# Earlier step inputs, an earlier half scan and shifted small products in an S5 and retention block

**Profile.** One profiled execution on the slowest core, in us unless ns is written; L12 is line 12 of the kernel. 1 busy time (PEld: TensorE's weight loads), 2 busy tenths in 40 slices (PEclk: granted clock), 3 DMA queues, 4 the chain that ended last, 5 costly groups with the idle time before them and its releaser, 6 DMA issues.

```text
span 757.8 us, 9267 instructions; the slowest of 8 cores (742.9 to 757.8 us)
## 1 busy us (share of the span) xinstructions
PE 710.4 (94%) x3522; PEld 579.4 (76%) x3522; DVE 526.4 (69%) x562; ACT 414.3 (55%) x510; POOL 128.5 (17%) x236
## 2 busy tenths in 40 slices
PE   8999999999799899999979989979988999989995
PEld 5888877888688787888858868768766887777863
DVE  4542599595498786343687796896993255979976
ACT  4564753534133553497848845636563346757764
POOL 4888880000000000110100000000411000102100
PEclk9999999999999999999999999999999999999999
DMA  8689656579269989879895947749796869999993
GB/s 258 230 266 298 238 176 204 187 221 255 86 173 300 310 266 315 284 262 301 274 342 159 303 154 217 255 165 317 206 318 238 250 202 320 335 322 340 329 329 133
DMA packets 71373, 192.06 MB, mean 253 GB/s; under 512 B 23456, under 2 KB 23584, under 8 KB 71072
## 3 DMA queue, kind: packets, MB, share of 16 engines
q1 hardware_dynamic: 62144, 162.19, 67.9%
q0 software_dynamic: 6016, 21.40, 8.8%
q10 hardware_dynamic: 3168, 7.87, 2.6%
HBM read 174.13 MB, written 17.30 MB: 253 GB/s over the span
## 4 chain that ended last, share of the span: by engine, by line
PE 60%; DVE 17%; DMA 15%; ACT 4%; issue 3%; ACTq 0%; SPq 0%; DVEq 0%; POOL 0%; POOLq 0%
PE psum L1613 18%; PE psum L1615 17%; PE psum L1614 17%; DMA raw<-in_wstream 7%; DVE rests L1198 4%; DMA raw<-in_xrow 3%; DMA more_raw<-in_wstream 2%; PE psum L1823 2%; PE psum L1845 2%; ACT heads L921 2%; DMA raw<-in_xT 2%; DMA m_ring<-m3d 1%; DVE mt L1412 1%; DVE state L1184 1%; DVE state L1300 1%
## 5 line engine op out<-in xcount | busy, mean ns | idle before, releaser
L1198 DVE TENSOR_TENSOR rests<-raw,heads 128x1024 fp32r<-128x1024 f32 x224 | 268.3, 1222 | 167.8 <-ACT heads L921 166.1
L921 ACT ACTIVATE heads<-raw 128x1024 fp32r<-128x1024 f32 x224 | 233.4, 1051 | 209.1 <-PE psum L1615 104.5
L1613 PE MATMUL psum<-heads,x_hi 128*128 128x512 f32 x360 | 145.5, 404 | 14.3 <-DVE rests L1198 12.5
L1614 PE MATMUL psum<-heads,x_lo 128*128 128x512 f32 x360 | 142.4, 395 | 0.0
L1615 PE MATMUL psum<-rests,x_hi 128*128 128x512 f32 x360 | 142.1, 395 | 0.0
L1613 PE MATMUL psum<-x_hi,heads 128*128 128x512 f32 x256 | 102.2, 399 | 3.0 <-DVE rests L1198 1.9
L1615 PE MATMUL psum<-x_lo,heads 128*128 128x512 f32 x256 | 100.5, 392 | 0.0
L1614 PE MATMUL psum<-x_hi,rests 128*128 128x512 f32 x256 | 100.5, 392 | 0.0
L1613 PEld LDWEIGHTS psum<-heads,x_hi 128*128 128x128 f32 x360 | 68.7, 191 | 33.9 <-DVE rests L1198 16.0
L1615 PEld LDWEIGHTS psum<-rests,x_hi 128*128 128x128 f32 x360 | 68.8, 191 | 14.9
L1614 PEld LDWEIGHTS psum<-heads,x_lo 128*128 128x128 f32 x360 | 68.9, 191 | 13.3
(11 more groups left out here) (242 smaller groups left out, 1023.0 us busy)
## 6 DMA issues: line engine op xcount, KB each, us to landing
raw<-in_wstream SPq DMA_DIRECT2D x208, 512.0 KB, 6.9
more_raw<-in_wstream SPq DMA_DIRECT2D x32, 512.0 KB, 18.0
raw<-in_xrow SPq DMA_DIRECT2D x28, 512.0 KB, 6.1
raw<-in_xT SPq DMA_DIRECT2D x16, 512.0 KB, 5.9
turned<-u_stage SPq DMA_DIRECT2D x16, 256.0 KB, 5.9
m2d<-m_stage ACTq DMA_DIRECT2D x8, 512.0 KB, 3.0
m3d<-m_stage POOLq DMA_DIRECT2D x8, 512.0 KB, 9.1
u_ring<-turned POOLq DMA_DIRECT2D x8, 512.0 KB, 8.5
```

The costliest lines, as they stand in the source:

```text
L921: A.activation(heads[:, n % HEADS_RING, 0:tiles, :], src[:, 0:tiles, :], ACT.Copy).then_inc(head_ready, 1)
L1198: V.tensor_tensor(rests_of[raw_place(e)][:, 0:tiles, :], src[:, 0:tiles, :], hi[:, 0:tiles, :], ALU.subtract).then_inc(rest_ready, 1)
L1613: T.matmul(bank, a_hi, b_hi, start=first, stop=False)
L1614: T.matmul(bank, a_lo, b_hi, start=False, stop=False)
```

**Old kernel.**

| what | value |
|---|---|
| time, median of 3 runs | 766.0 us (764.71 to 822.73) |
| the profiled execution's own time | 759.64 us |
| span of its slowest core | 757.8 us (cores: 742.9 to 757.8) |
| TensorE busy in matmuls | 710.4 us, 94% of the span |
| VectorE busy | 526.4 us, 69% |
| ScalarE busy | 414.3 us, 55% |
| GpSimd busy | 128.5 us, 17% |
| DMA | 192.06 MB, mean 253 GB/s |
| mean granted TensorE clock, medians of the dies | 0.978 and 0.986 |

**Task.**

```python
h    = rms_norm(x, norm_pre)
proj = h @ w_in                       # u_s, z_s, q, k, v, z_r, gl_s, gl_r
y_s  = s5_mixer(u_s, ...) * silu(z_s) # 64 groups of 16 channels, 64 complex states each
y_r  = retention(q, k, v) * silu(z_r) # chunks of 64 rows, 8 heads
m    = sigmoid(gl_s) * (y_s @ w_proj_s5) + sigmoid(gl_r) * (y_r @ w_proj_ret)
x    = x + rms_norm(m @ w_out, norm_post)
...
# s5_mixer: x_l = a * x_(l-1) + B u_l (associative scan over the rows), y = Re(C x) + D u,
# then gelu and a half-GLU with w_glu
```

**Change tried.** All eight step inputs are issued in the window jobs: the first at the third own step behind window step 39 (the last u job), the others at window steps 41 to 47 (the second k job); before, five were at window steps 43 to 47 and three among the m steps. Scan parts 0 to 3 are issued at window steps 44 to 47 instead of at m steps 2, 4, 5, 6; parts 4 to 7 and those of the carries at m steps 5, 6, 9, 10, 12, 13 instead of 8, 9, 10, 12, 13, 14; the copies of the carries at m step 11 instead of 13. The last two window parts and all m3 parts are issued one window step sooner, the first two window products one step later. `u_ring` and `m2_ring`, the temporaries of k's rotation and those of the second half scan have other addresses, and `u_own` is shifted by 512 bytes; waits follow. The first step inputs wait for 12 of the 16 stores of u, the fifth for all; job 5 waits at its start for the states of the first step input, and its bank 3 is taken last and alone waits for own job 2.

```diff
@@ -240,17 +240,17 @@
 ROOT_AT = {window_at(12): 0, window_at(21): 1}
 SIGNS_AT = window_at(15)
 SCALE_AT = window_at(17)
-WINDOW_AT = {window_at(n): j for j, n in enumerate((18, 19, 21, 23, 25, 27, 29, 30))}
-M3_AT = {window_at(n): j for j, n in enumerate((31, 32, 33, 34, 35, 36, 37, 38))}
-TURN_AT = {window_at(n): j for j, n in enumerate((20, 21, 23, 26, 27, 29, 30, 31))}
-STEP_IN_AT = {t: j for j, t in enumerate([window_at(n) for n in (43, 44, 45, 46, 47)] + [nth("m", 1), nth("m", 2), nth("m", 3) - 3])}
+WINDOW_AT = {window_at(n): j for j, n in enumerate((18, 19, 21, 23, 25, 27, 28, 29))}
+M3_AT = {window_at(n): j for j, n in enumerate((30, 31, 32, 33, 34, 35, 36, 37))}
+TURN_AT = {window_at(n): j for j, n in enumerate((21, 22, 23, 26, 27, 29, 30, 31))}
+STEP_IN_AT = {t: j for j, t in enumerate([window_at(39) + 3] + [window_at(n) for n in range(41, 48)])}
 T_W = window_at(47)
 K_AT = {window_at(13): (3, 0), window_at(14): (1, 2), T_W + 1: (6,), T_M: (4,), T_M + 2: (5,), T_M + 4: (7,)}
 K_HEAD_AT = {T_W + 2: (0, 1, 2, 3), T_M + 1: (4,), T_M + 3: (5, 6)}
 K_REST_AT = {T_W + 3: (0, 1), T_M: (2, 3), T_M + 3: (4,), T_M + 5: (5, 6)}
-SCAN_AT = {nth("m", n): parts for n, parts in ((2, (0,)), (4, (1,)), (5, (2,)), (6, (3,)), (8, (4,)), (9, (5,)), (10, (6,)), (12, (7,)),
-                                               (13, (8, 9, 10, 11)), (14, (12, 13, 14, 15)))}
-CARRIES_AT = nth("m", 13)
+SCAN_AT = {**{window_at(44 + n): (n,) for n in range(4)},
+           **{nth("m", n): parts for n, parts in ((5, (4,)), (6, (5,)), (9, (6,)), (10, (7,)), (12, (8, 9, 10, 11)), (13, (12, 13, 14, 15)))}}
+CARRIES_AT = nth("m", 11)
 SUMS_AT = {after("m", 0): 0, after("m", 1) + 6: 1, after("m", 2) + 6: 2, V_STEPS[0]: 3}
 K_TURN_AT, Q_TURN_AT = V_STEPS[10], V_STEPS[11]
 SCORES_AT = {V_STEPS[12]: 0, V_STEPS[14]: 1}
@@ -348,22 +348,21 @@
         zeros_sb = at("zeros_sb", S5 + 41472, [P, COLS])
         (lam_r, lam_i, step_sb, par_re, par_im, s_a, s0, s1, s2, s3, s4, s5, s6, s7, s8, s9) = [
             small[:, n, :] for n in range(16)]
-        k_cos = at("k_cos", S5 + 37376, [P, 2 * HEADS, HALF_QK])
-        k_sin = at("k_sin", S5 + 39424, [P, 2 * HEADS, HALF_QK])
-        k_rot = at("k_rot", S5 + 41472, [P, QK])
+        k_cos = at("k_cos", UR, [P, 2 * HEADS, HALF_QK])
+        k_sin = at("k_sin", UR + 2048, [P, 2 * HEADS, HALF_QK])
+        k_rot = at("k_rot", UR + 4096, [P, QK])
 
 
         state = at("state", S5, [P, CHUNKS, 2, 32])
-        u_own = at("u_own", S5 + 49152, [P, GROUPS + 1, OWN_CHUNKS])
+        u_own = at("u_own", S5 + 49664, [P, GROUPS + 1, OWN_CHUNKS])
         kz_lo = at("kz_lo", KZ, [P, PAST, QK], F32R)
         kz_hi = [at(f"kz_hi{b}", X + (16384 + 2048 * b if b < 4 else 49152 + 2048 * (b - 4)), [P, QK], F32R) for b in range(PAST)]
         mt = [[at(f"mt{m}_{part}", offset, [P, 4, QK], F32R) for part, offset in enumerate(pair)]
               for m, pair in enumerate(((X, X + 8192), (X + 32768, X + 40960), (S5 + 32768, S5 + 40960), (X + 16384, X + 49152)))]
-        u_ring = at("u_ring", UR, [P, 2, 8, CHUNKS])
-        m2_ring = at("m2_ring", UR + 8192, [P, 2, 8 * P])
+        u_ring = at("u_ring", UR + 8192, [P, 2, 8, CHUNKS])
+        m2_ring = at("m2_ring", S5 + 41472, [P, 2, 8 * P])
         k_own = at("k_own", RS + 2048, [P, QK])
         tree_t0, tree_t1 = at("tree_t0", S5 + 33280, [P, 32, 2, 16]), at("tree_t1", S5 + 37376, [P, 32, 2, 16])
-        half_t0, half_t1 = at("half_t0", UR, [P, 32, 2, 16]), at("half_t1", UR + 4096, [P, 32, 2, 16])
         carries = at("carries", UR, [P, 30, 2, 32])
         scan_t0, scan_t1 = at("scan_t0", UR + 12352, [P, 8, 2, 32]), at("scan_t1", RS, [P, 8, 2, 32])
         sc = at("sc", UR + 8192, [P, GROUPS + 1, OWN_CHUNKS])
@@ -811,7 +810,7 @@
             def load_step_inputs(j):
                 if j < 2:
 
-                    pool.wait_ge(u_stored, 16 * 16)
+                    pool.wait_ge(u_stored, 12 * 16)
                     pool.wait_ge(m2_stored, 8 * 16)
                     pool.wait_ge(norm_full, 2)
                     for stored in m3_stored:
@@ -819,6 +818,8 @@
                 else:
                     pool.wait_ge(step_in_full, j - 1)
                     pool.wait_ge(u_own_taken, j - 1)
+                if j == 4:
+                    pool.wait_ge(u_stored, 16 * 16)
                 pool.dma_start(u_ring[:, j % 2], turned[j].rearrange("(p g c) -> p g c", p=P, g=8)).then_inc(u_loaded[j % 2], 16)
                 pool.dma_start(m2_ring[:, j % 2], m2d[j]).then_inc(m2_loaded[j % 2], 16)
 
@@ -967,9 +968,6 @@
                     set_turner(j + 1)
                 if j:
                     act.wait_ge(m2_stored, 16 * j)
-                else:
-                    act.wait_ge(k_rotated, 4)
-                    act.wait_ge(kz_ready, 4)
                 for stage, part in zip((m2_stage[:, 0:6 * P], m2_stage[:, 6 * P:8 * P]), turned_parts(bank, 0, P)):
                     A.activation(stage.rearrange("p (b g n) -> p b g n", b=part.shape[1], n=P), part, ACT.Copy).then_inc(m2_taken, 1)
                 act.wait_ge(m2_taken, 2 * j + 2)
@@ -1000,9 +998,8 @@
                     act.wait_ge(m2_stored, 8 * 16)
                     for stored in m3_stored:
                         act.wait_ge(stored, 4 * 16)
-                    act.wait_ge(half_scanned, 1)
-                    act.wait_ge(lags_stored, 16)
-                    act.wait_ge(k_own_ready, 1)
+                    act.wait_ge(half_scanned, 2)
+                    act.wait_ge(step_in_full, 8)
                 for n in range(4):
                     f = 4 * m + n
                     A.activation(mt[m][0][:, n, :], psum[:, 4 * (m % 2) + n, :], ACT.Copy, scale=gain_sb[:, f:f + 1]
@@ -1059,6 +1056,7 @@
             def keep_carries():
 
                 act.wait_ge(half_scanned, 2)
+                act.wait_ge(k_own_ready, 1)
                 A.activation(carries[:, 0:14], state[:, 7:PAST_CHUNKS:8], ACT.Copy).then_inc(carries_kept, 1)
                 A.activation(carries[:, 14:30], state[:, PAST_CHUNKS:CHUNKS], ACT.Copy).then_inc(carries_kept, 1)
 
@@ -1316,13 +1314,15 @@
                     if part == 0:
                         dve.wait_ge(state_act, 16 * (half + 1))
                         if half == 0:
-                            dve.wait_ge(k_own_ready, 1)
                             dve.wait_ge(scan_factors_ready, 1)
+                            for stored in m3_stored:
+                                dve.wait_ge(stored, 4 * 16)
                         else:
+                            dve.wait_ge(half_scanned, 1)
                             dve.wait_ge(step_in_full, 8)
                             dve.wait_ge(u_own_taken, 8)
                     level, first, pairs = ((0, 0, 32), (0, 64, 32), (1, 1, 32), (2, 3, 16))[part]
-                    carry(state, ((tree_t0, tree_t1), (half_t0, half_t1))[half], level, first, 1 << level, pairs,
+                    carry(state, (tree_t0, tree_t1), level, first, 1 << level, pairs,
                           slice(16 * half, 16 * half + 16), half_scanned if n % 4 == 3 else None)
                 else:
 
@@ -1355,9 +1355,7 @@
                     dve.wait_ge(step_done, after("k", job))
                 if b == 6:
 
-                    for stored in m3_stored:
-                        dve.wait_ge(stored, 4 * 16)
-                    dve.wait_ge(m2_stored, 8 * 16)
+                    dve.wait_ge(u_stored, 16 * 16)
                 rotate(psum[:, bank, :].rearrange("p (g d) -> p g d", d=HALF_QK), k_cos, k_sin, k_rot[:, :], b, k_rotated)
                 done = K_ORDER.index(b) + 1
                 dve.wait_ge(k_rotated, done)
@@ -1635,7 +1633,7 @@
                     if job == 4:
                         pe.wait_ge(norm_spread, 2)
                     if job == 5:
-                        pe.wait_ge(own_taken, own_order(2))
+                        pe.wait_ge(state_act, 4 * step_inputs_before(t))
                     if job >= 3:
                         pe.wait_ge(u_taken, job - 2)
                         pe.wait_ge(m2_taken, 2 * turns_before(t))
@@ -1715,10 +1713,15 @@
                     pe.wait_ge(rest_ready, SPLITS[X_ENTRIES[8 * (job // 3) + i]])
                 last = i == 7
                 order = [(k, n) for n in range(4) for k in range(2)] if last else [(k, n) for k in range(2) for n in range(4)]
+                if job == 5 and i == 0:
+                    order = [(k, n) for k in range(2) for n in range(3)] + [(k, 3) for k in range(2)]
                 for at, (k, n) in enumerate(order):
                     cols = slice(P * n, P * n + P)
                     f = 2 * i + k
                     bank = bank_of[n]
+                    if job == 5 and i == 0 and (k, n) == (0, 3):
+
+                        pe.wait_ge(own_taken, own_order(2))
                     if kind == "u":
                         bank = by_block(bank)
                         ops = w_hi[:, k, cols], w_lo[:, k, cols], x_hi[:, :, f, :], x_lo[:, :, f, :]
@@ -1829,13 +1832,7 @@
```

(8 more changed lines are left out.)

**Forecast.** The prediction took TensorE to bound the kernel, with only its waits to win: 4 + 1 + 3 + 2.4 + 1 - 2 - 1, about 8 us, giving 758 us. The range was 748 to 768 us in 8 of 10 cases.

**After the run.** Change in run time: -2.9%.

| | before | changed |
|---|---|---|
| time, median | 766.48 us (4 runs, 764.71 to 822.73) | 743.24 us (4 runs, 741.34 to 746.86) |
| ratio | | 0.971, 95% interval 0.9659 to 0.9761: faster |
| the profiled execution's own time | 759.64 us | 741.34 us |
| span of its slowest core | 757.8 us | 739.5 us |
| median of the 8 core spans | 748.7 us | 735.2 us |

A forecast was written before the change was run, and what follows sets the result against it.

The forecast's parts named there:

- the waits for window parts: Window products on TensorE wait 5.5 us; with the last two window parts a step sooner about 3 us go.
- the stalls in the m steps: Two stretches, 440 to 460 and 480 to 500 us: of 7.5 us idle 4 come back, plus about 1 of clock.
- The step input behind k's rotation: A step input that waits 2.4 us for k's rotation moves ahead of it: 2.4 us go.
- The new wait at job 5: At job 5's start, four state copies, 4.3 us, cost about 2 us of wait; loads under busy DMA cost 1 us.
- The carries: The carries of the scan end earlier, which may spare 1 us.
- The danger I named: Early loads delay the weight stream; the first step input's chain stops TensorE over 10 us at job 5: 770 us.

**Why the prediction was right in direction and too small.**

The forecast was 758 us, 748 to 768; measured were 743.2 us, 4.8 us below that range, and faster by over 2%, which was given 0.2. The direction and most mechanisms were right; the sizes were not. The step that failed is the price of TensorE's waits. The forecast took back 3 us of the waits for window parts and 5 us (4 of waits, 1 of clock) of the stalls in the m steps, as if a stall shrank with the work moved; both ended altogether, and with them the low clock behind them: 7.3 and 8.8 us. The second miss is the base: the sum was taken off 766 us, where later executions of the kernel before in which no core ran below a mean clock of 0.97 took 755.0 to 761.5. Neither alone leaves the range: 766 less the 15 us measured below is 751, and 758 less the 8 us forecast is 750.

**What made the kernel faster.** TensorE waits less: 45.3 us of idle time in the median over the cores before, 33.0 after, for the same 3522 matmuls, and less low clock behind the waits. By kernels with parts of the change, in spans of undisturbed cores (751.7 us before): the window and m3 parts a window step sooner, with the first two window products a step later, bring 8.2 us alone (743.5), the early step inputs 4.5 us more (744.0 to 739.5 with the scan late and the window work in both), the early scan some 1 to 5 us more (739.5 to 738.4; 745.8 to 743.2 in the times). The largest single part is the window work.

**The window parts: 3 us forecast, 7.3 measured.** TensorE's window products waited 5.5 us for window parts made by VectorE; I gave back 3 of them. All went, and with them what follows a wait. The order of work shows it. TensorE before, core 2, a window product that waited and the matmuls around it (start, duration, idle time ahead of it):
```profile
191.09 0.39 PE L1615 MATMUL psum<-x_lo,heads 128*128 128x512 f32 x1
193.68 3.55 PE L1823 MATMUL psum<-turner,window 128*128 128x144 f32 x16 [2.20 <-DVE window L1269]
196.86 0.80 PE L1613 MATMUL psum<-x_hi,heads 128*128 128x512 f32 x1
```
and in the changed kernel, where the window part is done ahead of it:
```profile
189.20 0.39 PE L1613 MATMUL psum<-x_lo,heads 128*128 128x512 f32 x1
189.43 2.12 PE L1826 MATMUL psum<-turner,window 128*128 128x144 f32 x16
191.29 0.50 PE L1611 MATMUL psum<-x_hi,heads 128*128 128x512 f32 x1
```
The 16 products of 144 columns take 3.55 us behind the wait and 2.12 us without it. The next product on that core waited 1.9 us and took 2.23, so the low clock does not follow every wait. Windows 28 to 32 went from 34.5 to 28.7 us and windows 18 to 28 from 66.0 to 64.5, in all 7.3 us, and the kernel with this part alone has the same lengths (10.9 + 53.6 and 28.7). The first two products a step later, which I did not price, stand where the 1.5 us were gained.

**The m steps: 4 us of waits and 1 us of clock forecast, 8.8 us measured.** TensorE stalls there behind VectorE's rests, and the change takes four scan parts (17.4 us of VectorE's time) out of the m steps; I expected the parts left there to keep a part of the stalls. m 5 to m 6 fell from 15.7 to 12.2 us and m 9 to m 10 from 17.5 to 12.2, both without a gap. The two stretches of the kernel before, core 4:
```profile
434.40:451.30 16.90, 13.86 (x56) 11.03 (x56) 16.69 (x16) 6.58 (x7) 0.00 (x0) 0.91 0.53 172
480.00:495.60 15.60, 12.55 (x55) 10.06 (x54) 15.39 (x15) 6.96 (x7) 0.00 (x0) 1.00 0.57 195
```
VectorE between m 9 and m 10, before and then changed, core 4 (start, duration, last column the tile written and what is read):
```profile
480.75 1.23 DVE L1198 TENSOR_TENSOR rests<-raw,heads 128x1024 fp32r<-128x1024 f32 x1
481.89 1.22 DVE L1295 TENSOR_TENSOR half_t<-state,scan_re 128x1024 f32<-128x1024 f32 x1
...
485.54 1.23 DVE L1300 TENSOR_TENSOR state<-state,half_t 128x1024 f32<-128x1024 f32 x1
486.80 1.23 DVE L1198 TENSOR_TENSOR rests<-raw,heads 128x1024 fp32r<-128x1024 f32 x1
487.94 1.22 DVE L1295 TENSOR_TENSOR half_t<-state,scan_re 128x1024 f32<-128x1024 f32 x1
...
492.85 4.63 DVE L1198 TENSOR_TENSOR rests<-raw,heads 128x1024 fp32r<-128x1024 f32 x4
```
```profile
469.66 2.36 DVE L1196 TENSOR_TENSOR rests<-raw,heads 128x1024 fp32r<-128x1024 f32 x2
471.94 1.22 DVE L1293 TENSOR_TENSOR tree_t<-state,scan_re 128x1024 f32<-128x1024 f32 x1
...
475.59 1.22 DVE L1298 TENSOR_TENSOR state<-state,tree_t 128x1024 f32<-128x1024 f32 x1
476.85 4.63 DVE L1196 TENSOR_TENSOR rests<-raw,heads 128x1024 fp32r<-128x1024 f32 x4
```
Two full parts of 4.9 us stood between the takings and the last four rests, and VectorE was busy 15.39 of that stretch's 15.60 us, while TensorE's matmuls there need 12.2 us. With one full part VectorE's sum is 12.10 us, just at TensorE's. In these stretches the stall is no share that shrinks with the work: it is what VectorE's sum has over TensorE's, and it ends when the sum fits. With the scan's second half back at the late steps, and the first half still early, this one stretch took 17.2 us again on core 4, VectorE busy 16.99 of them. The Trainium skill, "VectorE: DVE Perf Modes", section "The TRN2 errata — SBUF-src ops pay a fixed extra latency per instruction", gives (N + 151) / 0.96 ns for a float32 `tensor_tensor` add; for 1024 elements that is an estimate of 1224 ns. The trace agrees: 1.22 to 1.23 us for each.

Not all of the 8.8 us belongs to the scan. With only the scan put back late, m 9 to m 10 took 17.2 us again, but m 5 to m 6 only 13.8; with the step inputs late as well it took 16.8. So most of the gain at m 5 to m 6 comes with the step inputs that left the m steps. And of the scan's own gain a part is paid elsewhere, 2.9 us between window step 47 and m 0: the kernel with only the scan put back took 745.8 us, 2.6 more than the changed one.

**The step input behind k's rotation: 2.4 us forecast, 3.9 us measured.** A step input's product waited 2.4 us for k's rotation and now runs ahead of it. m 0 to m 3 fell from 49.3 to 40.1 us, of which 5.3 us are the three products that moved; 3.9 us are waits and clock. Putting the step inputs back among the m steps, with the scan late, raised the undisturbed cores from 739.5 to 744.0 us.

**The new wait at job 5: 2 us plus 1 us for DMA forecast, 4.5 us measured, and 2.9 us unpriced.** Job 5, the second k job, now waits at its start for ScalarE's four copies of the first step input's states. The chain that ended the wait in the changed kernel, core 2:
```profile
286.06 1.03 ACT state L990
...
288.16 1.03 ACT state L990
...
289.23 0.79 PE psum L1611
290.02 0.43 PE psum L1612
...
293.44 0.43 PE psum L1611
293.86 0.34 PE psum L1612
294.20 0.23 PE psum L1613
```
TensorE waits for the last of the four copies; the eleven matmuls behind the wait then take 4.97 us before they are back at 0.23 each, where eleven at 0.23 take 2.5: a wait of 4.9 us costs some 2.4 us more. Windows 39 to 42 grew by 9.8 us, of which 5.3 are moved products. The copies themselves are 4.2 us. They also start late, and that comes from DMA. ScalarE in the changed kernel, core 2:
```profile
284.03 1.06 ACT L922 ACTIVATE heads<-raw 128x1024 fp32r<-128x1024 f32 x1 [1.83 <-DMA raw<-in_wstream]
284.99 4.19 ACT L990 ACTIVATE state<-psum 64x512 f32<-64x512 f32 x4
```
The step input's product had ended at 281.6 us, but the copies stand behind this head in ScalarE's order, and the head waited for its weight block until 284.03 us, so they started 3.4 us later than the product allowed. The same order stands on six of the eight cores (1.0 to 4.0 us between the product's end and the first copy); on the two others the product itself came late. No run moved the copies ahead of that head, and none shows whether the step input's own loads are what made the weight blocks late. And scan part 3 at window step 47 holds up the rests there, 2.9 us that I had no term for: with the scan put back, window step 47 to m 0 takes 14.2 us instead of 17.0.

**The carries: 1 us forecast.** m 13 to v 8 fell from 62.8 to 60.2 us, 2.6 us by the medians; with only the scan and the carries put back late it takes 60.0 us just the same (24.9 + 35.1 instead of 29.4 + 30.8), so this is not shown to come from the carries.

**The base.** The sum of these terms is about 15 us: 7.3 + 8.8 + 3.9 + 2.6, less 4.5 and 2.9. Undisturbed cores give 14.9 us where both kernels ran on one chip. The forecast took its sum from 766 us. The kernel before takes 755.0 to 761.5 us in the nine later executions in which no core ran below 0.97, and, but for one of 758.17, 762.96 us or more in all others; the changed kernel's first four, all undisturbed, took 741.3 to 746.9. From 758 to 743 are the 15 us of this sum. The other 8 us up to 766.5 fit disturbed cores in the timed executions of the kernel before, whose clocks were not recorded; that part is argued, not shown.

**The danger I named** was a stop of over 10 us at job 5 behind m3 store, load, product and copies, with 770 us. It did not come. With the window and m3 parts put back to their old steps this chain did stand on the path (8.4 us of idle time from window 39 to 41 instead of 3.7), and the kernel lost 8.9 us on undisturbed cores; but some 8 of these are the window products' own waits, which come back with it. So the earlier window work holds the danger off, and what it would have cost by itself stays open.

**What to carry to other kernels.**

Compare, stretch by stretch between two fixed steps, the follower engine's sum with the leader's: where it is larger the leader stalls by the difference, and moving one piece out can end the stall altogether, while an average over the kernel (69% here) shows nothing. Price a wait on TensorE with the slow matmuls that can follow it, here 0 to 2.4 us behind a wait of 2 to 5. And when a product moves ahead, follow every reader of its bank, as the wait moves to the copies that free it, and look at what stands ahead of these copies in their engine's order.

**What the runs showed of the hardware.**

- Behind some waits the 128x512 matmuls start 0.43 us apart instead of 0.23: the granted clock is at its lower level, 1.2 GHz instead of 2.4. After TensorE's gap of 4.9 us that lasted ten matmuls and part of an eleventh. Waits of one length differ in it: in the kernel before, core 4, TensorE was idle 3.0 us between m 5 and m 6 and the mean granted clock of that stretch was 0.91, and it was idle 3.0 us between m 9 and m 10 at 1.00. The Trainium skill, "TensorE: Matmul & The Clock Gate", section "What's actually happening", says that the throttled state is the default and that activity releases it; the trace agrees, 0.43 falls to 0.23 under back-to-back matmuls.
- Cores run below 0.97 in pairs (0 and 1, 2 and 3, and so on; of 70 executions with recorded clocks one has a pair on either side of it, 0.967 and 0.977). Where such an execution was profiled, the granted clock stands at 0.81 for 83 to 243 us on both cores of the pair: with the window work put back late it was 0.81 from 460 to 600 us on core 2, which ended at a mean of 0.940. In one execution of the kernel with the second half late the pairs 0 and 1, 2 and 3 had 0.837, 0.835, 0.840, 0.839 and spans of 798.6 to 802.4 us, while cores 6 and 7 had 0.978 and 0.986 and 742.3 and 733.7 us. A pair at 0.92 ends some 15 to 27 us later, as much as this whole change brings or more, so on one chip the times of five and six executions could not order kernels that undisturbed cores put 7 us apart.
